# A seventeenth place for expert weights, an order of places from a table, and the first products placed between the gathers

### Which function is being tuned?

```python
def grouped_moe(h, router_w, router_bias, w_gate, w_up, w_down):
    ...
    gates = jnp.sum(jax.nn.one_hot(e_idx, N_EXPERTS, dtype=jnp.float32) * w[..., None], axis=1)
    out = jnp.zeros_like(t)
    for e in range(N_EXPERTS):
        he = jax.nn.silu(t @ w_gate[e]) * (t @ w_up[e])
        out = out + gates[:, e:e + 1] * (he @ w_down[e])

for i in range(DEPTH_2):                      # two layers
    ...
    y = diff_attention(...) if i % N_MIXERS == 0 else chunked_attention(...)
    x = x + g1 * y
    h = rms_norm(x, norm_ffn_g[i]) * (1.0 + sc2) + sh2
    x = x + g2 * grouped_moe(h, router_w, router_bias, moe_w_gate[i], moe_w_up[i], moe_w_down[i])
```

### Which lines change?

- Places are named by number, and turn r takes place `PLACE_ORDER[r % 17]`. The order is 8, 9, 10, 0, 1, 16, 11 to 15, 2 to 7.
- Place 16 is new: a new tile last_place of 4 KiB a partition, and grow0, which is made 128x1024. It is loaded by two half transfers, as place 1 is. The second grow becomes the C_HOT region of con, so that SBUF grows by one tile only.
- SP issues the first 17 loads in the old order of places, with place 16 directly behind the last two w_o loads. In layer 0 it waits for mod_rows 256, in layer 1 for e_used of the whole of layer 0.
- `pair_pe`: in pair 0, gather 2 is issued behind the product of turn 0, and gather 3 behind that of turn 1; ahead of turn 0 only gathers 0 and 1 stand.
- Two pairs of semaphores are joined (small_hi/small_lo into small_halves, gbm_done into g_done), with the same waits.

```diff
-PLACES = 16
+PLACE_ORDER = (8, 9, 10, 0, 1, 16, 11, 12, 13, 14, 15, 2, 3, 4, 5, 6, 7)
+PLACES = len(PLACE_ORDER)
...
-        grow = [sb(f"grow{n}", [P, HALF]) for n in range(2)]
+        grow_0 = sb("grow0", [P, UNITW])
+        grow = [grow_0[:, 0:HALF], con[:, C_HOT:C_HOT + HALF]]
...
+        last_place = sb("last_place", [P, UNITW])
...
+        def place_unit(n, h):
+            if n == SPLIT:
+                return con[:, C_LEV:C_LEV + UNITW] if h == 0 else row[:, R_LNF:R_LNF + UNITW]
+            if n == LAST_PLACE:
+                return last_place[:, :] if h == 0 else grow_0[:, :]
+            return place(n)[:, h, :]
+
+        def place_of(r):
+            return PLACE_ORDER[r % PLACES]
...
@@ pair_pe
                     pair_up(pe, r, psum[kind], xe[:, p % 2, :, :], j == 0, j == 3).then_inc(e_used, 1)
+                    if p == 0 and kind == 0 and j < 2:
+                        gather_pe(pe, l, 0, j + 2)
...
@@ expert_load
+                    elif n == LAST_PLACE:
+
+                        if l == 0:
+                            sp.wait_ge(mod_rows, 256)
+                        else:
+                            sp.wait_ge(e_used, TURNS)
...
-                for r in (1, *range(5, 11)) if l == 0 else (0, 1, *range(5, 11)):
-                    expert_load(r)
+                def first_loads(places):
+                    for n in places:
+                        expert_load(PLACE_ORDER.index(n))
+
+                first_loads((1, *range(5, 11)) if l == 0 else (0, 1, *range(5, 11)))
                 load_square(w_o, U_WO[l], range(RING, KC))
-                for r in (0, 2, 3, 4) if l == 0 else (2, 3, 4):
-                    expert_load(r)
-                for r in range(11, TURNS):
+                first_loads((LAST_PLACE, 0, 2, 3, 4) if l == 0 else (LAST_PLACE, 2, 3, 4))
+                first_loads(range(11, LAST_PLACE))
+                for r in range(PLACES, TURNS):
                     expert_load(r)
...
-                for b in range(4):
+                for b in range(2):
                     gather_pe(pe, l, 0, b)
```

More of the change, by code:

```diff
@@ L326, in build_program, with place @@
         hn_lo = sb("hn_lo", [P, T, D], F32R, over="hn_lo_at")
-        SPLIT = 1
-        def eplace(r):
-            n = r % PLACES
+        SPLIT, LAST_PLACE = 1, 16
+        IN_TWO = (SPLIT, LAST_PLACE)
+        def place(n):
             if n == 0:
@@ L343, in eplace @@
             return a_raw[n - 14][:, :, :]
+        def place_unit(n, h):
[6 more added lines that the diff above has]
+            return PLACE_ORDER[r % PLACES]
         def eunit(r, h):
-            if r % PLACES == SPLIT:
-                return con[:, C_LEV:C_LEV + UNITW] if h == 0 else row[:, R_LNF:R_LNF + UNITW]
-            return eplace(r)[:, h, :]
+            return place_unit(place_of(r), h)
         def eturn(l, r):
-            return (32 if r % PLACES == SPLIT else 16) * (l * len(range(r % PLACES, TURNS, PLACES)) + r // PLACES + 1)
+            return (32 if place_of(r) in IN_TWO else 16) * (l * len(range(r % PLACES, TURNS, PLACES)) + r // PLACES + 1)
         fg = wk(6144, 2, S + 2)
@@ L405, in build_program @@
         w_hi_done, w_lo_done, w_used = sem("w_hi_done"), sem("w_lo_done"), sem("w_used")
-        small_hi, small_lo = sem("small_hi"), sem("small_lo")
+        small_halves = sem("small_halves")
         nrm_sq, nrm_rs, nrm_inv, hn_done = sem("nrm_sq"), sem("nrm_rs"), sem("nrm_inv"), sem("hn_done")
@@ L496, in ada_part @@
         def ada_part(n, h):
-            place = ADA_PLACE[n]
-            if place == 16:
+            at = ADA_PLACE[n]
+            if at == 16:
                 return hn[:, h, :]
-            if place >= 3:
-                return eunit(place, h)
-            if n < ADA_BLOCK and place == 2:
+            if at >= 3:
+                return place_unit(at, h)
+            if n < ADA_BLOCK and at == 2:
                 return he_raw[:, h, :] if h == 0 or n == ADA_LATE else wk(1024, UNITW)
-            return ada_at[place][h] if n < ADA_BLOCK else wk((2 * place + h) * UNITW, UNITW)
+            return ada_at[at][h] if n < ADA_BLOCK else wk((2 * at + h) * UNITW, UNITW)
         def ada_count(n):
@@ L1674, in expert_load @@
                 def expert_load(r):
-                    p, m = r // LOADS, r % LOADS
+                    p, m, n = r // LOADS, r % LOADS, place_of(r)
                     if r >= PLACES:
                         sp.wait_ge(e_used, TURNS * l + r - PLACES + 1)
-                    elif r == 0:
+                    elif n == 0:
                         if l == 0:
@@ L1684, in expert_load @@
                             sp.wait_ge(e_used, TURNS)
-                    elif r == SPLIT:
+                    elif n == SPLIT:
                         sp.wait_ge(x_done, X_AT["lnf"])
@@ L1689, in expert_load @@
                             sp.wait_ge(e_used, TURNS)
-                    elif r < 5:
-                        first = 2 * (r - 2)
+                    elif n == LAST_PLACE:
[3 more added lines that the diff above has]
+                            sp.wait_ge(e_used, TURNS)
+                    elif n < 5:
+                        first = 2 * (n - 2)
                         sp.wait_ge(w_lo_done, max(c + 1 for c in range(U_WO[l], U_WO[l] + 8)
                                                   if c % RING in (first, first + 1)))
-                    elif r < 11:
-                        first = 2 * ((r - 5) % 3)
+                    elif n < 11:
+                        first = 2 * ((n - 5) % 3)
                         sp.wait_ge(w_used, max(c + 1 for c in range(U_QKV[l], U_WO[l]) if c % RING in (first, first + 1)))
@@ L1706, in expert_load @@
                             "e p n -> p e n")
-                    if r % PLACES == SPLIT:
+                    if n in IN_TWO:
                         for e in range(2):
-                            sp.dma_start(eunit(r, e), src[:, e, :]).then_inc(e_in[SPLIT], 16)
+                            sp.dma_start(eunit(r, e), src[:, e, :]).then_inc(e_in[r % PLACES], 16)
                     elif r == TURNS - 1:
-                        sp.dma_start(eplace(r)[:, :, 0:HALF], src[:, :, 0:HALF]).then_inc(e_in[r % PLACES], 16)
-                        sp.dma_start(eplace(r)[:, :, HALF:D], src[:, :, HALF:D]).then_inc(first_in, 16)
-                    else:
-                        sp.dma_start(eplace(r), src).then_inc(e_in[r % PLACES], 16)
-                for r in (1, *range(5, 11)) if l == 0 else (0, 1, *range(5, 11)):
-                    expert_load(r)
+                        sp.dma_start(place(n)[:, :, 0:HALF], src[:, :, 0:HALF]).then_inc(e_in[r % PLACES], 16)
+                        sp.dma_start(place(n)[:, :, HALF:D], src[:, :, HALF:D]).then_inc(first_in, 16)
+                    else:
+                        sp.dma_start(place(n), src).then_inc(e_in[r % PLACES], 16)
+                def first_loads(places):
+                    for n in places:
+                        expert_load(PLACE_ORDER.index(n))
+                first_loads((1, *range(5, 11)) if l == 0 else (0, 1, *range(5, 11)))
                 load_square(w_o, U_WO[l], range(RING, KC))
-                for r in (0, 2, 3, 4) if l == 0 else (2, 3, 4):
-                    expert_load(r)
-                for r in range(11, TURNS):
+                first_loads((LAST_PLACE, 0, 2, 3, 4) if l == 0 else (LAST_PLACE, 2, 3, 4))
+                first_loads(range(11, LAST_PLACE))
+                for r in range(PLACES, TURNS):
                     expert_load(r)
@@ L1871, in _ @@
                                      start=True, stop=True).then_inc(small_ps, 1)
-            pe.wait_ge(small_lo, 1)
+            pe.wait_ge(small_halves, 2)
             pe.wait_ge(small_copied, 1)
@@ L1923, in gate_piece @@
                     gate_pieces[0] += 1
-            pe.wait_ge(g_done, 1)
-            pe.wait_ge(gbm_done, 1)
+            pe.wait_ge(g_done, 2)
             pe.wait_ge(att_y, SWA_H)
@@ L2245, in small_split @@
                 act.wait_ge(const_in, 16 * CONST_DMAS)
[L2246 removed]
+                nc.scalar.activation(sw_r[:, :, 0:16], sw[:, 0, :, :], ACT.Copy).then_inc(small_halves, 1)
             t5s = work[0:A_H, 12324:12324 + 512]
@@ L2526, in _ @@
             dve.wait_ge(const_in, 16 * CONST_DMAS)
-            dve.wait_ge(small_hi, 1)
+            dve.wait_ge(small_halves, 1)
             nc.vector.tensor_tensor(sw_r[:, :, 16:32], sw[:, 0, :, :], sw_r[:, :, 0:16].bitcast(F32),
-                                    ALU.subtract).then_inc(small_lo, 1)
+                                    ALU.subtract).then_inc(small_halves, 1)
             for l in range(2):
@@ L2607, in _ @@
             dve.wait_ge(g_done, 1)
-            nc.vector.tensor_copy(gbm, bc(M_G, 8, P)).then_inc(gbm_done, 1)
+            nc.vector.tensor_copy(gbm, bc(M_G, 8, P)).then_inc(g_done, 1)
             grow_add(0)
```

2 lines of the change are left out of this document (1 added, 1 removed).

### What does the profiler show before the change?

The page is one execution under the profiler, slowest core; times in us unless marked ns, Lnnn a source line. Parts: engine busy times, 40 slices in busy tenths (PEclk is TensorE's granted clock), DMA queues, the critical chain, the costliest instruction groups (busy, mean ns, idle before and its releaser), DMA issues.

```text
span 1165.4 us, 17160 instructions
## 1 busy us (share of the span) xinstructions
PE 1094.7 (94%) x6756; PEld 735.1 (63%) x6756; DVE 604.6 (52%) x1164; ACT 424.0 (36%) x731; POOL 101.0 (9%) x193
## 2 busy tenths in 40 slices
PE   7999899999999989989999999888999999999986
PEld 7878567899999857767544434226878754343422
DVE  3488756767878655685323233227746522322223
ACT  6445534644544445473411111006537421110100
POOL 0211123010121110030000000002000100000000
PEclk9999999999999989999999999998999999999999
DMA  9977694997999768654899999996576679999996
GB/s 295 280 248 272 223 319 148 256 336 219 350 341 281 264 236 286 230 205 155 318 411 410 408 409 410 408 402 205 178 256 235 236 293 408 409 409 409 409 409 246
DMA packets 164719, 356.14 MB, mean 306 GB/s; under 512 B 10649, under 2 KB 79513, under 8 KB 164513
## 3 DMA queue, kind: packets, MB, share of 16 engines
q1 hardware_dynamic: 147600, 295.81, 69.8%
q0 software_dynamic: 17024, 59.26, 14.8%
q10 hardware_dynamic: 16, 0.02, 0.0%
HBM read 351.89 MB, written 7.36 MB: 308 GB/s over the span
## 4 chain that ended last, share of the span: by engine, by line
PE 72%; DMA 15%; DVE 7%; ACT 3%; issue 1%; POOL 1%; SPq 1%; POOLq 0%; DVEq 0%; ACTq 0%
PE bank L616 38%; PE bank L1214 13%; PE bank L1224 6%; DMA ering<-in_moe_w_up 3%; DMA work<-in_moe_w_up 3%; DMA ering<-in_moe_w_gate 3%; PE bank L1183 2%; PE bank L787 2%; PE bank L541 2%; DMA a_raw<-in_moe_w_up 2%; DMA a_raw<-in_moe_w_down 2%; DMA ering<-in_ada_w 1%; DVE wlo L606 1%; PE bank L921 1%; PE bank L1990 1%
## 5 line engine op out<-in xcount | busy, mean ns | idle before, releaser
L606 DVE TENSOR_TENSOR wlo<-wraw,whi 128x1024 fp32r<-128x1024 f32 x150 | 179.1, 1222 | 59.7 <-ACT whi L602 59.0
L602 ACT ACTIVATE whi<-wraw 128x1024 fp32r<-128x1024 f32 x150 | 153.8, 1053 | 55.9 <-PE bank L616 52.2
L616 PE MATMUL bank<-a_hi,whi 128*128 128x256 f32 x512 | 146.2, 286 | 0.3 <-DVE wlo L606 0.3
L616 PE MATMUL bank<-a_lo,whi 128*128 128x256 f32 x512 | 144.8, 283 | 0.0
L616 PE MATMUL bank<-a_hi,wlo 128*128 128x256 f32 x512 | 144.8, 283 | 0.0
L1214 PE MATMUL bank<-ering,work 128*64 128x512 f32 x576 | 129.6, 595 | 9.8 <-DMA ering<-in_moe_w_up 5.5
L1461 DVE TENSOR_TENSOR work<-work,bank 128x512 f32<-128x512 f32 x16 | 11.0, 688 | 202.6 <-PE bank L1214 202.6
L1350 ACT ACTIVATE o_hi<-work 128x512 fp32r<-128x512 f32 x32 | 20.2, 631 | 236.0 <-DVE work L1410 235.6
L616 PE MATMUL bank<-whi,a_hi 128*128 128x512 f32 x256 | 104.5, 408 | 0.8 <-DVE wlo L606 0.8
L616 PEld LDWEIGHTS bank<-a_hi,whi 128*128 128x128 f32 x512 | 98.1, 192 | 9.1 <-issue 7.0
L1214 PEld LDWEIGHTS bank<-ering,work 128*64 128x64 f32 x576 | 40.1, 137 | 97.2 <-issue 77.3
(11 more groups left out here) (336 smaller groups left out, 1854.9 us busy)
## 6 DMA issues: line engine op xcount, KB each, us to landing
ering<-in_moe_w_up SPq DMA_DIRECT2D x36, 1024.0 KB, 18.2
ering<-in_moe_w_down SPq DMA_DIRECT2D x36, 1024.0 KB, 18.0
ering<-in_moe_w_gate SPq DMA_DIRECT2D x36, 1024.0 KB, 17.4
work<-in_ada_w POOLq DMA_DIRECT2D x44, 512.0 KB, 7.7
ering<-in_ada_w POOLq DMA_DIRECT2D x38, 512.0 KB, 5.0
wraw<-in_w_in SPq DMA_DIRECT2D x28, 512.0 KB, 7.5
wraw<-in_a_w_qkv SPq DMA_DIRECT2D x24, 512.0 KB, 5.3
work<-in_moe_w_down SPq DMA_DIRECT2D x12, 1024.0 KB, 18.8
```

Source lines behind the costliest of these rows:

```text
L602: nc.scalar.activation(w_hi(c), wraw[:, c % RING, :], ACT.Copy).then_inc(w_hi_done, 1)
L606: nc.vector.tensor_tensor(w_lo(u[0]), wraw[:, u[0] % RING, :], w_hi(u[0]).bitcast(F32), ALU.subtract).then_inc(w_lo_done, 1)
L616: mm = nc.tensor.matmul(out_ap, l, r, start=first and n == 0, stop=last and n == len(terms) - 1)
```

### How long did it take before?

| | us |
|---|---|
| median of three runs | 1163.28 |
| runs | 1161.19 to 1168.87 |
| span of the profiled execution | 1165.4 |
| PE (TensorE matmul) busy | 1094.7 (94%) |
| DVE busy | 604.6 (52%) |
| ACT busy | 424.0 (36%) |
| POOL busy | 101.0 (9%) |
| HBM read | 351.89 MB, 308 GB/s over the span |

### What was expected?

Each layer's expert part was taken as bound by a load stream at fixed rate. Gains of 2.57 + 1.3 = 3.9 us per layer, 7.8 in all, gave 1163.3 - 7.8 = 1155.5 us, range 1151 to 1160.5.

### Faster or slower?

Run time went down by 0.52%.

Fifteen runs of the changed kernel gave a median of 1158.65 us (1153.64 to 1164.56), fifteen of the kernel before 1165.81 us. The ratio is 0.9948 with a 95% interval of 0.993 to 0.9966: 6.1 us less (4.0 to 8.2). That is within 1%, clear of noise, and in the stated range; 7.8 us less were forecast, and a time of 1155.5 us. Of the 3.1 us between that time and the measured one, 2.5 come from its base: the forecast started from the three early runs of the kernel before, whose median was 1163.28, and not 1165.81.

The account below looks back on a forecast made before the run.

Parts of the forecast that it names:

- The bound: Expert part of each layer ends with a full-rate load stream: its start plus number of loads x 2.57 us.
- The seventeenth place: Ahead of the stream in each layer, one load moves into idle transfer time: gain 2.57 us per layer.
- The first turn earlier: At the stream's restart, first load issued 1.67 us earlier; effective start 1.3 us earlier per layer.
- gather 2 and turn 1 follow: Behind turn 0 in layer 0: 568.95 + 1.74 + 1.0 + 1.74 = 573.43, second load issued at 573.66 against 574.31.
- My lower bound for this term: At the stream's restart, if only the third load counts, starting turn 0 earlier gives -0.4 us.
- The order of places: Turns 6 to 10 lie in the places filled last, with 13 us of cover: no effect.
- rival 2: At the stream's restart, half loads leave with their 0.5 us loss; term 2.2 us, whole time 1153.8 us; chance 0.08.
- Halved loads: Place 16 loaded in two halves, six turns per layer, five in the stream: taken as costing nothing.
- Rival 3: In the stream, each added half costs 1.1 us: 5.5 us against 3.9 gained per layer, 1166.5 us; chance 0.06.
- The sum: Over both layers: 2.57 + 1.3 = 3.9 us per layer, 7.8 us in all, 0.7%.
- rival 4: TensorE becomes the bound in the expert part; gain stops near 2 us a layer, 1159.3 us; chance 0.05.
- The sign against the second term: The 1.3 us from an earlier turn 0 is wrong if first stretches behind the restart stay under 350 GB/s.

Follow-up runs that it names:

- 4 us later start: Changed kernel with 17 more filler products (4.0 us) ahead of the first gather in each layer: ratio 1.0024 to the kernel before.
- plain order: Changed kernel with all four gathers ahead of turn 0 and places used 0 to 16: stage 204.65 and 204.41 us, ratio 0.9961.
- place 16 loaded last: Changed kernel with place 16's first load issued behind place 15, not behind w_o: stage 203.37 and 203.77 us, ratio 0.9945.
- place and order only: Changed kernel with all four gathers ahead of turn 0 again: mean stage 204.0 us, ratio 0.9973 to the kernel before.
- place 14: Kernel before, with this place also loaded by two half transfers: stage 206.77 and 206.96 us, ratio 1.0002.
- three gathers first: Changed kernel with three gathers ahead of turn 0 and gather 3 behind turn 1, run twice: mean stage 204.2 us, ratios 0.9968 and 0.9958.

### Why was the prediction right?

**The bound** was right. End = start of the stream + number of its loads x 2.57 us: a load less shortens the stage, a shifted start shifts the end (4 us later start), and the plateau is untouched.

**The seventeenth place**, forecast 2.57 us per layer, hidden by idle time: measured 2.3 us in plain order. The missing 0.3 is within the spread of two equal stages. The cover was as said, and was even larger than needed (place 16 loaded last).

**The first turn earlier**, forecast 1.3 us per layer: mis-sized. The first issue did come 1.61 us earlier (1.67 said), with a wait of 0.25 us for xe (0.35 said). The step that failed is "gather 2 and turn 1 follow", where a gather stood at 1.0 and a turn at 1.74 us. Between products of the other kind the two cost 3.04 us, so against the kernel before the second issue is only 0.27 us early (0.65 said) and the third 1.04 us late (0.37 said). With these issue times the prediction's own sum gives 0.66 and not 1.3. With 16 places 0.75 us were measured, but on top of place and order only 0.2 to 0.3 (203.7 against 204.0). That the order had already mended what the gaps between the first loads spoil again would explain this second part; it is argued, not shown, and stays open. My lower bound for this term, -0.4, was the case in which only the third load counts; with the measured issue that would be -1.0, which did not come.

**The order of places**, forecast nothing: measured 0.56 us. The mechanism that fits is the one of rival 2, halves that leave the restart and take their 0.5 us loss with them, which I had priced but given 0.08. With place and order only the loss behind the restart is 0.6 us against 0.9 to 1.0. It came together with the opposite of what that rival also assumed, a restart without gaps.

**Halved loads**, forecast nothing: right in the stream (206.9 against 206.8). Rival 3 would have cost 5.5 us a layer; the five halved loads of place 14 cost nothing that can be seen. At the head of the stream the price is about 0.5 us each. The rule of the Trainium skill ("DMA: Bandwidth & Descriptors", section "Anatomy of one DMA", a fixed 2.0 us for each transfer) would as an estimate have made it 10 us a layer. The trace doesn't agree; the page states the figure for transfers issued by GpSimd, and these are issued by SP.

**The sum**: 2.3 + 0.56 + 0.2 to 0.3 = 3.1 us per layer and 6.2 us in all, against 7.8 forecast and 6.1 (4.0 to 8.2) measured. (The three terms are steps of one path from before to after, so they add up by themselves; what is a check is the measured 6.1.) The forecast of the whole was close partly by luck: an error of -1.0 us in the restart met one of +0.56 in the order. TensorE's waits for loads fell from 7.8 us to 4.9 (2.2 + 0.7 + 0.6 + 0.6 + 0.5 + 0.3) in layer 0, and rival 4 did not come.

**The signs named beforehand.** This profile runs 3.7 us ahead from the first gather on. With that put back, the first issue is at 571.0 (570.9 said) and turn 91 at 768.4, 1.1 us later than the 767.3 said. The load of place 16 moved into the idle time and the plateau kept its 408 to 409 GB/s. The sign against the second term came too: of the stretches behind the restart, 342, 365, 324, 379 and 344 GB/s, three stay under 350.

**The profile itself** misled by 4 us: of the 10.1 us between the two spans, 2.8 and 3.5 are the stages and 3.7 lie ahead of the first gather, where the code is the same.

### What carries over to other kernels?

Where a stream of transfers at its full rate ends a stage, count two things only: when the stream starts, and how many loads are in it; every load brought into idle time ahead is worth its own time, if it is really idle there. The first issue alone does not set that start: later ones that come too far apart take part of it back, so read the issue times of the first three or four. Put small transfers where the queue is full, not at its head, and measure such terms by a stage between two marks, since whole times scatter more than the term.

### What did the runs show of the hardware?

- Changing between kinds of matmul costs TensorE time: a gather (eight 128x256 products) and a turn (eight 128x512 products of 64 columns) take 3.04 us when they alternate and 2.72 us when each stands with its like; with ten 128x128 products in place of the gather it is 3.18 and 2.84. What in the change takes the time was not separated.
- While the queue refills, the transfer engines can count as busy and move less: 252 to 365 GB/s at a share of 0.95 to 1.05 where the first loads are issued 3.18 us apart, against 407 to 409 at 1.02 in the plateau. With loads issued 1.72 us apart it was 381 to 416 from 2.1 us behind the first issue on. Why is open; three gathers first showed that issue times alone don't explain it.
- The granted clock can fall to 0.5 (1.2 of 2.4 GHz) for about 2 to 8 us in the same place of the same kernel in one execution and not in another, around waits of TensorE of 3.4 us in all (416 to 424), and in four layers of the profiles around the first gathers, while TensorE was busy. In one of them the first issue was 0.85 us late:

```profile
560.00:562.00 2.00, 2.00 (x17) 2.00 (x17) 1.90 (x6) 0.00 (x0) 0.00 (x0) 0.84 1.02 408
562.00:564.00 2.00, 2.00 (x12) 2.00 (x11) 1.19 (x6) 0.00 (x0) 0.00 (x0) 0.50 0.80 313
```

These are stretches of the changed kernel run again; its first gather started at 562.56.
